# Six blocks of a two-layer kernel joined into one, with rounded products for the stick-breaking sums

### What does this kernel compute?

```python
def stick_breaking(q, k, v):
    ...
        z = jnp.einsum('bhqd,bhkd->bhqk', q[:, :, q0:end], k[:, :, :end]) * scale
        ...
        log_keep = jnp.where(mask, jax.nn.log_sigmoid(-z), 0.0)
        log_w = jax.nn.log_sigmoid(z) + lax.cumsum(log_keep, axis=3, reverse=True) - log_keep
        a = jnp.where(mask, jnp.exp(log_w), 0.0)
        outs.append(jnp.einsum('bhqk,bhkd->bhqd', a, v[:, :, :end]))

def cross_attn(hn, memn, wq, wk, wv, wo):
    ...
    q = (hn @ wq).reshape(B, T, XA_HEADS, XA_DH) * (XA_DH ** -0.5)
    k = (memn @ wk).reshape(B, M, XA_HEADS, XA_DH)
    v = (memn @ wv).reshape(B, M, XA_HEADS, XA_DH)
    s = jnp.einsum('bqhd,bmhd->bhqm', q, k).astype(jnp.float32)
    p = jax.nn.softmax(s, axis=-1).astype(v.dtype)
    o = jnp.einsum('bhqm,bmhd->bqhd', p, v).reshape(B, T, XA_HEADS * XA_DH)
    return o @ wo
```

### What was edited?

The six `with nc.Block` statements become one: the code of all parts is indented into a single block, and the engines no longer meet between parts. Where the meeting had ordered two engines, a wait on a semaphore is added. Four more things change with it. The product of the softplus sums with the ones matrix is taken on the high and the low part, rounded, instead of on the whole in float32. One gate slab moves from the end of the recurrence to behind the first group's scores. Two more slots for own slabs lie in the place of the compression weights and are filled once those have been used. The memory in natural order is no longer loaded a second time for cross attention: it is turned back from `memT` by 16 transposes, and its copies to SBUF and that of the weighted sum are shared by ScalarE and VectorE; some fillers go. Cut, and without the lines that only change their indentation:

```diff
-OWN_RING = OWN_SHARED + 3
+OWN_BESIDE_END = OWN_SHARED + 3
+OWN_RING = OWN_BESIDE_END + 2
+OWN_SIGNAL = list(range(OWN_BESIDE_END)) + list(range(OWN_SHARED, OWN_SHARED + 2))
-OWN_SLOT = list(range(OWN_SHARED, OWN_RING)) + list(range(OWN_EARLY + 1)) + [0, 1] + list(range(OWN_EARLY + 1, OWN_SHARED))
+OWN_SLOT = (list(range(OWN_SHARED, OWN_BESIDE_END)) + list(range(OWN_EARLY + 1)) + [0, 1]
+            + list(range(OWN_BESIDE_END, OWN_RING)) + list(range(OWN_EARLY + 1, OWN_SHARED)))
...
-        with nc.Block(no_gpsimd_drain=True) as block:
...
+                        if i % 4 == 0:
+                            pe.wait_ge(bank_read, gates_read - (3 if i < HH else 1) + i // 4 % 2)
                         mm = pe.transpose(by4(0, 4)[:, i, :], fk[:, h * T + t * P:h * T + (t + 1) * P], ident[:, :])
                 mm.then_inc(ke_turned, 1)
+                pe.wait_ge(qk_turned, 5)
...
                 mm.then_inc(o_turned, 1)
-                gate_slab(pe, SIG_GA, 0)
...
-                    for j in range(NH_G):
-                        mm = pe.matmul(psum[:, banks_of(g) + j, P:T], neg_ones[:, :], of(za, g)[:, j, T:C3],
-                                       start=False, stop=True, skip_group_check=True)
+                            mm = pe.matmul(psum[:, b, P:T], ones_r[:, :], m[:, T:C3], start=False, stop=True,
+                                           skip_group_check=True)
                     mm.then_inc(r_done, 1)
...
                 z(0)
+                gate_slab(pe, SIG_GA, 1)
+                pe.wait_ge(Sp_ready, 4)
                 z(1)
...
                 if OWN_TURN[n] > 1:
                     sp.wait_ge(own_used, OWN_LAST_IN_SLOT[n] + 1)
+                elif slot >= OWN_BESIDE_END:
+                    sp.wait_ge(N_["hid_done"], 1)
...
-                for t in range(NT):
-                    sp.dma_start(mem[:, t, :], ins["mem"][0, t * P:(t + 1) * P, :]).then_inc(M_["landed"], 16)
-                feed_own(sp, range(18, 22))
+                feed_own(sp, range(OWN_EARLY + 6, OWN_FIRST + 4))
...
-                keep_warm(pe, 2, 1)
+                def turn_memory(n):
+
+                    t, k0 = divmod(4 * n, KD)
+                    for k in range(k0, k0 + 4):
+                        mm = pe.transpose(psum[:, 4 + n % 2, (k - k0) * P:(k - k0 + 1) * P], memT[:, k, t * P:(t + 1) * P],
+                                          ident[:, :])
+                    mm.then_inc(M_["turned"], 1)
+
                 att_norm.wait_ready(pe)
                 own_project(pe, S_WQ, own_hT, 0)
+                turn_memory(0)
                 pe.wait_ge(O_["rows_copied"], 1)
                 turn_rows(pe, xq, 2).then_inc(O_["rows_turned"], 1)
+                turn_memory(1)
...
-                pe.wait_ge(M_["landed"], 16 * (2 * NT + 1))
+                pe.wait_ge(M_["ready"], 2 + 4)
...
-                dve.wait_ge(A_["o_done"], 2)
-                dve.tensor_tensor(zT[:, :, :], halves(2).rearrange("p (k q) -> p k q", k=KD),
-                                  gains[:, 4, :].unsqueeze(2).to_broadcast([P, KD, P]), ALU.mult)\
-                   .then_inc(G_["cat_ready"], 1)
+                dve.wait_ge(A_["o_done"], 1 + 2)
+                dve.wait_ge(G_["cat_ready"], 2 + 1)
+                dve.tensor_copy(zT[:, 4:8, :].rearrange("p k q -> p (k q)"), psum[:, 3, :]).then_inc(G_["cat_ready"], 1)
```

More of the change, by code:

```diff
@@ L73 @@
 OWN_TURN = [OWN_SLOT[:n + 1].count(OWN_SLOT[n]) for n in range(N_OWN)]
+OWN_LOADS = [[OWN_SIGNAL[m] for m in OWN_SLOT[:n + 1]].count(OWN_SIGNAL[OWN_SLOT[n]]) for n in range(N_OWN)]
 OWN_LAST_IN_SLOT = [max((m for m in range(n) if OWN_SLOT[m] == OWN_SLOT[n]), default=None) for n in range(N_OWN)]
@@ L238, in build @@
         x_scaled, root_spread = sem("x_scaled"), sem("root_spread")
-        own_landed = [sem(f"own_landed{i}") for i in range(OWN_RING)]
+        own_landed = [sem(f"own_landed{i}") for i in range(OWN_BESIDE_END)]
         first_landed = own_landed[0:2]
@@ L764, in build @@
[L764 to L769, removed]
@@ L915, in build @@
[L915 to L924, removed]
@@ L925, in build @@
[L925 to L932, removed]
@@ L933, in build @@
-        gates_read = state["banks"]
-        out_split = sem("mixer_output_split")
-        with nc.Block(no_gpsimd_drain=True) as block:
+            end_slabs(5)
+            hg.close()
+            sbx = ExitStack()
+            osT = sb("osT", [P, SH // 2, T], ctx=sbx)
+            to_line("src_b", sbx)
+            src_b = [sb(n, [P, KD, T], F32R, ctx=sbx) for n in ("inH2", "inL2")]
+            sbk = ExitStack()
+            sba = ExitStack()
+            C3 = 3 * P
+            NH_G, N_SETS = 2, 3
@@ L1137, in own_landed_wait @@
-        def own_landed_wait(pe, n):
-            slot = OWN_SLOT[n]
-            pe.wait_ge(own_landed[slot], 16 * OWN_TURN[n] + (LANDED_BEFORE[slot] if slot < len(LANDED_BEFORE) else 0))
-            return own_slots[slot]
-        def own_project(pe, s0, lhsT, bank):
-            for i in range(4):
-                slab = own_landed_wait(pe, s0 + i)
-                for kk in range(2):
-                    k = 2 * i + kk
-                    for q in range(NQ):
-                        mm = pe.matmul(psum[quadrant(q), bank, 0:256], lhsT(k),
-                                       slab[:, kk * D + q * 256:kk * D + (q + 1) * 256],
-                                       start=(k == 0), stop=(k == KD - 1))
-                mm.then_inc(own_used, 1)
@@ L1354, in build @@
-        A_ = {n: sem("na_" + n) for n in ("s_done", "c_done", "max_ready", "exp_ready", "scaled", "t_done",
-                                          "pT_ready", "o_done")}
-        hid_parts = kc2[:, 0, 0, :]
-        gV = lambda t, h: proj2[:, SL_GV + h // 2, t * 256 + (h % 2) * GV:t * 256 + (h % 2 + 1) * GV]
-        rows = lambda h: slice((h % 2) * GD, (h % 2 + 1) * GD)
-        group = lambda g: slice(g * ND, (g + 1) * ND)
-        two = lambda r, sl: proj2[r, sl, :].rearrange("p (a t) -> p a t", a=2)
@@ new lines, in build @@
+            part = lambda i: proj[:, SIG_GB + i, :]
+            split_os = Split(osT, src_in)
+            mix_lo = sem("mix_lo")
+            out_banks = state["banks"]
+            out_gates = gates
+            end_slabs(8 - N_EARLY_OUT)
+            x_added = sem("residual_added")
+            added = {"n": 4, "squares": 4 * NT}
+            square_summed = sem("squares_summed")
+            mx.close()
+            sbx.close()
+            first.close()
+            om = ExitStack()
+            place = sb("place", [P, 2 * NT * TO + T], ctx=om)
@@ new lines, in build @@
+            rg = ExitStack()
+            own_ring = sb("own_ring", [P, OWN_EARLY, SLAB], ctx=rg)
+            own_slots = [own_ring[:, i, :] for i in range(OWN_EARLY)]
+            own_used = sem("own_slab_used")
+            O_ = {n: sem("own_" + n) for n in ("constants_landed", "selected", "x_ready", "squared", "summed", "mean_ready", "rooted",
+                                               "scaled", "turned", "ready",
+                                               "rows_copied", "rows_turned", "rowsT_ready")}
@@ new lines, in build, with feed_own @@
+            O_n = {"norms": 0}
+            def feed_own(sp, which):
+                for n in which:
+                    slot = OWN_SLOT[n]
+                    late = slot - OWN_EARLY - 1 - RING
+                    if OWN_TURN[n] > 1:
+                        sp.wait_ge(own_used, OWN_LAST_IN_SLOT[n] + 1)
+                    elif slot >= OWN_BESIDE_END:
+                        sp.wait_ge(N_["hid_done"], 1)
+                    elif slot >= OWN_SHARED:
+                        if slot > OWN_SHARED:
+                            sp.wait_ge(M_["squared"], NT)
+                    elif late >= 0:
+                        sp.wait_ge(slab_used, N_SLABS - 1 + min(late // 2, 1))
+                    elif slot > OWN_EARLY:
+                        sp.wait_ge(split_ready, N_SLABS - RING + slot - OWN_EARLY)
+                    elif slot == OWN_EARLY:
+                        sp.wait_ge(O_["selected"], 1)
+                    sp.dma_start(own_slots[slot], ins["w_own"][n, :, :]).then_inc(own_landed[OWN_SIGNAL[slot]], 16)
@@ new lines, in own_landed_wait, with own_project @@
+            def own_landed_wait(pe, n):
+                slot = OWN_SLOT[n]
+                pe.wait_ge(own_landed[OWN_SIGNAL[slot]], 16 * OWN_LOADS[n] + (LANDED_BEFORE[slot] if slot < len(LANDED_BEFORE) else 0))
+                return own_slots[slot]
+            def own_project(pe, s0, lhsT, bank):
+                for i in range(4):
+                    slab = own_landed_wait(pe, s0 + i)
+                    for kk in range(2):
+                        k = 2 * i + kk
+                        for q in range(NQ):
+                            mm = pe.matmul(psum[quadrant(q), bank, 0:256], lhsT(k),
+                                           slab[:, kk * D + q * 256:kk * D + (q + 1) * 256],
```

(176 more changed lines are left out.)

567 lines of the change are left out of this document (219 added, 348 removed).

### Where does the old version spend its time?

How to read it: one execution, slowest core, us unless ns; L and a number is a source line. 1 busy time by engine, 2 the same in 40 slices (tenths; PEclk the granted TensorE clock), 3 DMA queues, 4 the chain that set the end, 5 groups by cost and what they waited for, 6 DMA issues and landing times. The chain is left out here.

```text
span 766.5 us, 11231 instructions; the slowest of 8 cores (759.4 to 766.5 us)
## 1 busy us (share of the span) xinstructions
PE 703.0 (92%) x4794; PEld 570.4 (74%) x4794; DVE 451.5 (59%) x623; ACT 315.3 (41%) x374; POOL 82.8 (11%) x123
## 2 busy tenths in 40 slices
PE   8999999989999999999999999999999897259775
PEld 8998878789899999888888888888899574123221
DVE  4585787685777857665455455355656113875444
ACT  5445666334457764445454453434356111010000
POOL 1400006001000000000000000103120001514310
PEclk9999999999999999999999999999999998555555
DMA  8645655513424445568777886488774995599995
GB/s 275 216 171 170 216 171 196 182 56 111 122 98 121 137 130 165 171 208 241 230 271 239 271 279 225 170 292 248 255 232 162 330 346 199 185 327 345 348 342 214
DMA packets 24626, 166.08 MB, mean 217 GB/s; under 512 B 3197, under 2 KB 3749, under 8 KB 5120
## 3 DMA queue, kind: packets, MB, share of 16 engines
q1 hardware_dynamic: 18960, 129.09, 51.6%
q0 software_dynamic: 5600, 36.25, 14.0%
q10 hardware_dynamic: 16, 0.01, 0.0%
HBM read 165.20 MB, written 0.14 MB: 216 GB/s over the span
## 5 line engine op out<-in xcount | busy, mean ns | idle before, releaser
L158 DVE TENSOR_TENSOR wL<-ring,wH 128x2048 fp32r<-128x2048 f32 x86 | 197.1, 2291 | 160.9 <-ACT wH L150 160.7
L150 ACT ACTIVATE wH<-ring 128x2048 fp32r<-128x2048 f32 x85 | 162.7, 1914 | 175.3 <-PE psum L164 99.1
L162 PE MATMUL psum<-wH,inH 128*128 128x512 f32 (+1 forms) x384 | 147.4, 384 | 1.0 <-DVE wL L158 0.9
L164 PE MATMUL psum<-wH,inL 128*128 128x512 f32 (+1 forms) x384 | 144.6, 377 | 0.0
L163 PE MATMUL psum<-wL,inH 128*128 128x512 f32 (+1 forms) x384 | 144.5, 376 | 0.0
L162 PE MATMUL psum<-inH,wH 128*128 128x256 f32 x360 | 104.3, 290 | 2.8 <-DVE wL L158 1.9
L163 PE MATMUL psum<-inL,wH 128*128 128x256 f32 x360 | 102.5, 285 | 0.0
L164 PE MATMUL psum<-inH,wL 128*128 128x256 f32 x360 | 102.5, 285 | 0.0
L162 PEld LDWEIGHTS psum<-wH,inH 128*128 128x128 f32 x384 | 72.3, 188 | 18.2 <-DVE wL L158 5.0
L164 PEld LDWEIGHTS psum<-wH,inL 128*128 128x128 f32 x384 | 72.3, 188 | 13.5
L163 PEld LDWEIGHTS psum<-wL,inH 128*128 128x128 f32 x384 | 72.4, 188 | 12.3
(11 more groups left out here) (493 smaller groups left out, 1023.5 us busy)
## 6 DMA issues: line engine op xcount, KB each, us to landing
ring<-in_w_stream SPq DMA_DIRECT2D x87, 1024.0 KB, 5.9
own_ring<-in_w_own SPq DMA_DIRECT2D x12, 1024.0 KB, 11.2
ring<-in_w_own SPq DMA_DIRECT2D x4, 1024.0 KB, 15.2
own_late_h<-in_w_own SPq DMA_DIRECT2D x4, 1024.0 KB, 18.3
own_beside<-in_w_own SPq DMA_DIRECT2D x3, 1024.0 KB, 9.4
own_late_l<-in_w_own SPq DMA_DIRECT2D x3, 1024.0 KB, 12.9
w<-in_cmp_w POOLq DMA_DIRECT2D x2, 1024.0 KB, 13.8
x<-in_w_own SPq DMA_DIRECT2D x2, 1024.0 KB, 14.3
```

The source lines that it names most:

```text
L150: act.activation(wH[:, slot, :], ring[:, slot, :], ACT.Copy).then_inc(hi_ready, 1)
L158: dve.tensor_tensor(wL[:, slot, :], ring[:, slot, :], wH[:, slot, :].bitcast(F32), ALU.subtract).then_inc(split_ready, 1)
L162: pe.matmul(out_, lhs[0], rhs[0], start=start, stop=False)
L164: return pe.matmul(out_, lhs[1], rhs[0], start=False, stop=stop)
```

### What were the times without the change?

| | |
|---|---|
| median of 3 runs | 773.71 us (771.93 to 774.08) |
| the profiled execution, its own time | 768.26 us |
| its span on the slowest core | 766.5 us |
| TensorE products busy | 703.0 us (92%) |
| VectorE busy | 451.5 us (59%) |
| ScalarE busy | 315.3 us (41%) |
| GpSimd busy | 82.8 us (11%) |
| transfers | 166.08 MB, mean 217 GB/s |

### Did it help?

Run time went down by 0.78%.

The changed kernel takes 767.11 us (median of 6 runs, 765.22 to 782.57) against 773.81 us for the kernel before on the same chip; the ratio is 0.9922, 95% interval 0.9898 to 0.9946. That is 6.0 us less (4.2 to 7.9 us). The highest times, as the 782.57 us here, come from executions in which some cores ran at a lower mean granted clock, and the ratios leave those out.

What follows compares the result with a forecast made beforehand. TensorE, 92% busy, was taken to bound the kernel almost everywhere the change acts. Boundaries -3.5, last own weight -3.1, transposes +0.5 and halved copy -0.3 summed to -6.4 us, so 767.3 us, range 762.0 to 771.5 us.

Steps and rivals of the forecast that it cites:

- The last own weight slab: Load ahead of the expert selection: TensorE's 3.1 us wait for it should vanish with two more slots and the memory turned.
- the idle window: From 580 to 585 us: transfer engines 0.01 busy for want of free slots; two 1 MB loads could go there.
- The five boundaries: Hand-overs between blocks: TensorE's waits of 4.0 us come back, less about 0.5 us of dependencies that then show: 3.5 us.
- The rounded ones product: Softplus sums with the ones: four passes per group either way, counted as nothing, bound 0.3 us a group over eight groups.
- The 16 transposes: Turning the memory on TensorE: they fall mostly into waits on copies and replace fillers, charged 0.5 us.
- the halved copy: Copy of the attention result: halving it returns about 0.3 us.
- The forecast's rival, 775 us: Ones products 2.4 us dearer, transposes 2 us on the path, 3.5 us boundary gain lost, transfers move the wait; slower: 0.04.
- the small terms: Added transposes of the memory, +0.5 us, and the halved copy of the attention result, -0.3 us.

Runs made afterwards that it cites:

- the transfers alone undone: The changed kernel without the two extra slots for own slabs and with the memory loaded a second time, still one block: 1.0001 of the kernel before.
- the second trace before: The kernel before, unchanged, profiled again for a second trace: 769.47 us.

### Why was the prediction right, and where a step of it missed?

The forecast was 767.3 us and 767.11 us were measured: the sum held, two of its terms did not, and it held because their errors nearly cancelled.

**The last own weight slab (forecast -3.1 us): the mechanism was right, the size too small.** This is the main cause of the outcome. A core's last slab of weights for its own tokens used to land after TensorE was ready for it (on 15 of 16 traced cores), and now it lands before on all eight. With the two extra slots gone and the memory loaded a second time, all else as changed, the kernel took 1.0001 times the time of the kernel before (0.9988 to 1.0015): the full 6 us back. With the slots alone gone it took 0.9954. The other way round, with the transfers moved and the boundaries and the gate slab as before, it took 0.9939: 4.7 us of the 6.0 us are there.

The step that failed was to size the term by the 3.1 us that TensorE waits on one core of one trace. That is not a typical wait: the other seven cores of that trace waited 0.4 to 1.7 us, and those of a second one zero to 1.7 us. It is not the whole cost either. On that core the granted clock was 0.70 from 646 to 650 us, behind the wait, and the transposes behind it took 1.23 us where the other cores took 0.71:

```profile
646.12 1.07 PE L1149 MATMUL psum<-own_late_h,own_hT 128*32 128x256 f32 x16 [3.07 <-DMA own_late_h<-in_w_own]
647.79 1.23 PE L1157 MATMUL psum<-ident,pq 128*128 128x128 f32 x4 [0.59 <-ACT pq L2394]
```

And the wait is a difference between two arrivals, TensorE's and the slab's, so it grows with the time saved in between. With the transfers alone undone, TensorE reached the products with the last own slabs 3.1 us sooner than in the kernel before (68.9 and 72.0 us, counted from the second layer's first compression product, at some 567 us), while the slab landed no sooner (76.8 us, against 75.8 and 76.0 us in two traces before). On one of its slow cores TensorE waited three times, 1.64, 1.69 and 1.40 us, and on the eight cores 3.8 to 4.8 us in all. After the waits the granted clock was 0.50 (1.2 GHz) instead of 1.00 (2.4 GHz) on all eight, and the next three groups took 1.94, 1.22 and 1.16 us instead of 1.07, 0.71 and 0.72, another 1.8 us. The Trainium skill, "TensorE: Matmul & The Clock Gate", section "HAM oscillation — how this bites in real kernels", says that waits for transfers between stretches of products can bring the clock down again; the trace agrees, by the 0.50 behind the three waits.

From 612 to 632 us the transfers ran at 332 to 351 GB/s on every core in the two traces before and in those without the two extra slots, so only fewer or earlier bytes could bring the slab sooner. The Trainium skill, "DMA: Bandwidth & Descriptors", section "Where 436 GB/s comes from", puts the limit of a core's share of HBM at about 358 GB/s; the traces agree with it. 3 MB fewer behind the idle window, at 340 GB/s, are 9 us by estimate; measured, the last slab lands 67.2 us after the compression's start, 8.6 to 8.8 us sooner than before. TensorE takes it up 3.6 to 5.6 us after it has landed, so some 4 us of the moved transfers are slack now.

**The five boundaries (forecast -3.5 us): the step that missed.** It took each wait at a boundary, 1.0, 1.0, 0.8, 0.6 and 0.6 us, as time to be had back. With all five boundaries and the gate slab at its old place put back into the changed kernel, the time was 0.9939 of the kernel before against 0.9922 without them, 1.3 us, with -1.4 to 4.0 us allowed by the intervals; by the traces it is 1.1 us, all of it at the last two boundaries. The first boundary's 1.0 us became part of a 1.9 us wait on ScalarE, which has 5 us of table load, rounding and copy in a row there. The second's went to VectorE: on core 0, at the full clock in both kernels, its last operation for the first softplus sum ends at 210.5 us before and 210.4 us after, and TensorE's sum starts at 210.59 and 210.47 us. The forecast allowed 0.5 us for such waits and held that nothing else stopped TensorE at the boundaries; it should have followed each boundary to the next wait of TensorE, where 1.03 us on ScalarE stood in the first trace already.

The clock is a further loss, on some cores. From 158 to 168 us the mean granted clock is below 1.00 on five of eight cores of the changed kernel, on two in the first trace of the kernel before:

```profile
core 4: us, PE busy (x) PEld busy (x) DVE busy (x) ACT busy (x) POOL busy (x), PEclk, DMA share, GB/s
158.00:168.00 10.00, 8.31 (x71) 8.00 (x72) 9.90 (x8) 0.71 (x1) 0.00 (x0) 0.83 0.29 107
core 5: us, PE busy (x) PEld busy (x) DVE busy (x) ACT busy (x) POOL busy (x), PEclk, DMA share, GB/s
158.00:168.00 10.00, 9.52 (x61) 9.00 (x62) 9.85 (x8) 0.40 (x1) 0.00 (x0) 0.57 0.30 107
```

Core 5, at 0.57, is the slowest of its run. From the recurrence's first transposes to the first softplus sum it takes 62.1 us; the cores at 1.00 take 58.4 to 58.5 us, and those of the kernel before at 1.00 take 57.8 us, with the second boundary's 1.0 us in it. So the early gain is nearly nothing even at the full clock, as the waits on ScalarE and VectorE use it up. Over all traces, 16 of 24 cores of the kernels without boundaries show a lower clock in this window, and 10 of 40 of those with them. That goes with the single 1.9 us wait in place of two of 1 us, but no run changed that wait alone, so the cause of the lower clock is argued and not shown.

**The rounded ones product (forecast 0): right.** The eight groups of the stick-breaking part take 68.2 us from the first softplus sum to the last product with the values, before and after.

**The 16 transposes (forecast +0.5 us) and the halved copy (-0.3 us).** From the keys of cross attention to its scores the stage takes 5.9 us before and after, so the transposes cost nothing that shows. From the scores to the product with the value weights it is 11.0 us before and 10.0 us after, with fewer fillers and the shared copies: 1.0 us instead of 0.3.

**What the range covered.** The forecast's rival, 775 us, had four parts: rounded ones products that cost more, transposes fully on the path, boundary time that comes back as waits, and transfers that only move the wait. The third happened, for the most part; the others did not. From the kernel before, the transfers with the small terms brought 4.7 us where 2.9 us were forecast (3.1, less 0.5, plus 0.3), and the boundaries with the gate slab 1.3 us where 3.5 us were. One 1.8 us too small and one 2.2 us too large nearly made up for each other, which is luck; that 767.3 us agrees with 767.11 us is no evidence for the terms. Taken away from the changed kernel, the transfers are worth 6.1 us.

Of the 4.4 us by which the changed kernel's first expert scores come earlier than in the second trace before, the ends of the traces show 3.8 us. The part of the experts took 116.4 and 117.7 us in the two traces before, 118.3 us in the changed kernel and up to 120.7 us in the others. Transfers fill it in all of them, and its length goes with their rate: from 670 to 750 us they ran at 338 to 343 GB/s in the two traces before, at 329 to 339 GB/s in the changed kernel's, and at 327 to 334 GB/s in those of the kernels with the transfers or the slots undone, which ran on another chip than the second trace before. Why the rate differs stays open; so does the part of the measured 6.0 us that lies beyond these 4 us, though its lower bound is 4.2 us.

### What carries over to other kernels?

A wait for a transfer is the gap between two arrivals. Before summing gains, ask for each whether it lies between the work that starts the transfers and that wait: if so it is worth nothing until the transfer comes earlier, and the transfer's own term grows by it. And read the wait on every core: 3.1 us on one stood beside 0.4 to 1.7 us on the other seven. A wait at a block boundary is worth only what the next dependency leaves of it; look at the engine that releases the next product, and whether its work is a chain without gaps. And work that covers a boundary must stay ahead of it: one gate slab moved past a boundary turned a 1.0 us wait into 6.4 us.

### What did the runs show that was not expected?

- Without the moved transfers, removing the boundaries and the other changes on TensorE brought 0.0 us (1.0001). With the transfers moved, the kernel gained 4.7 us with boundaries and gate slab as before and 6.0 us without. Whether the boundaries' part really depends on the transfers, the times don't resolve; the traces show the 3.1 us saved in the second layer waited away.
- 3.8 to 4.8 us of waits on late slabs are followed by the lower clock on all eight cores, and products of the same form then take 1.94 us for 1.07 us.
- Two rounded products of 128 columns for each plain one cost as much as the plain ones: 1.20 us a group against 1.16 us.
